# VectorE order in the remote-key stage: sums added after the scans, one norm measurement between two low parts, gains after the last sums

## What was changed

On VectorE the scans of group g + 1 move to the end of group g, ahead of both `add_sums` of group g; `add_sums(g, 0)` now follows them, and the first late tile is measured between the two `add_sums`, the other one after them. The first tile of `NORMED_IN[g]` is measured between the low parts of the turned keys of pair 0 and pair 1. After the last group, the low parts of windows 3 and 4, `add_sums(NG - 1, 1)` and the low part of window 5 stand ahead of `gain_sums(0)`; the low part of window 6 moves ahead of `gain_sums(1)`. On ScalarE `end_soften` (two passes over both pairs) moves ahead of the third tile's root. No instruction is added or removed, and each does the same work.

```diff
--- before.py
+++ after.py
@@ -751,9 +751,9 @@
                     for T in NORMED_IN[g][1:2]:
                         root_x(T)
                     soften_part(g + 1, 1)
+                    end_soften(g + 1)
                     for T in NORMED_IN[g][2:3]:
                         root_x(T)
-                    end_soften(g + 1)
                     for T in NORMED_IN[g]:
                         if T in X_BY_ACT:
                             scale_x(T)
@@ -1011,6 +1011,16 @@
                 x = x_tile[T][0:GR, :]
                 dve.tensor_tensor(x_lo[T][0:GR, :], x, x_hi[T][0:GR, :].bitcast(F32), ALU.subtract).then_inc(x_split_lo, 1)
 
+            def scan_gates(g):
+                dve.wait_ge(soft_step, 6 * (g + 1))
+                if g:
+                    dve.wait_ge(carried, g)
+                else:
+                    dve.wait_ge(set_done, 3)
+                for p in range(NPAIR):
+                    dve.tensor_tensor_scan(er[:, p, 1:GRP + 1], ps[:, z_bank(g, p), 0:GRP], er[:, p, 1:GRP + 1], er[:, p, 0:1],
+                                           ALU.add, ALU.add).then_inc(scanned, 1)
+
             def add_sums(g, p):
                 dve.wait_ge((kx_half, kx_done)[p], g + 1)
                 group = ps[:, 4 + 2 * p:6 + 2 * p, :].rearrange("p b n -> p (b n)")
@@ -1064,18 +1074,16 @@
             dve.tensor_copy(key_shift[:], ps[:, SHIFT_BANK[1], NPAIR * P:NPAIR * (P + 1)]).then_inc(key_shift_set, 1)
             for g in range(NG):
                 tiles = next_tiles(g)
-                dve.wait_ge(soft_step, 6 * (g + 1))
-                if g:
-                    dve.wait_ge(carried, g)
+                if g == 0:
+                    scan_gates(g)
                 else:
-                    dve.wait_ge(set_done, 3)
-                for p in range(NPAIR):
-                    dve.tensor_tensor_scan(er[:, p, 1:GRP + 1], ps[:, z_bank(g, p), 0:GRP], er[:, p, 1:GRP + 1], er[:, p, 0:1],
-                                           ALU.add, ALU.add).then_inc(scanned, 1)
-                for T in NORMED_LATE[g - 1] if g else ():
+                    add_sums(g - 1, 0)
+                for T in NORMED_LATE[g - 1][:1] if g else ():
                     measure_x(T)
                 if g:
                     add_sums(g - 1, 1)
+                    for T in NORMED_LATE[g - 1][1:]:
+                        measure_x(T)
                 else:
                     level_x(GT + 2)
                 for p in range(NPAIR):
@@ -1093,6 +1101,9 @@
                 if g == NG - 1:
                     turn_lo(WINDOWS[0])
                 for p in range(NPAIR):
+                    if p:
+                        for T in NORMED_IN[g][:1]:
+                            measure_x(T)
                     dve.wait_ge(kd_hi, NPAIR * g + p + 1)
                     cols = slice(p * P, (p + 1) * P)
                     dve.tensor_tensor(kd_tok[1][0:GR, :, cols],
@@ -1100,13 +1111,14 @@
                                       kd_tok[0][0:GR, :, cols].bitcast(F32), ALU.subtract).then_inc(kd_lo, 1)
                 if g == NG - 1:
                     turn_lo(WINDOWS[1])
-                for T in NORMED_IN[g]:
+                for T in NORMED_IN[g][1:]:
                     measure_x(T)
                     if T - 1 in X_BY_DVE and T - 1 in NORMED_IN[g]:
                         level_x(T - 1)
-                if g == NG - 1:
-                    turn_lo(WINDOWS[2])
-                add_sums(g, 0)
+                if g < NG - 1:
+                    scan_gates(g + 1)
+            turn_lo(WINDOWS[2])
+            add_sums(NG - 1, 0)
             whole = kx.rearrange("p d (i n) -> p d i n", i=NPAIR)
 
             def gain_sums(p):
@@ -1122,6 +1134,10 @@
                     dve.scalar_tensor_tensor(whole[:, d, p], gains[:, 1, :], side_sums[:, d, p:p + 1], whole[:, d, p],
                                              ALU.mult, ALU.add).then_inc(kx_whole, 1)
 
+            turn_lo(WINDOWS[3])
+            turn_lo(WINDOWS[4])
+            add_sums(NG - 1, 1)
+            turn_lo(WINDOWS[5])
             gain_sums(0)
             dve.wait_ge(kd_summed, NPAIR * NG)
             for d in range(2):
@@ -1129,13 +1145,9 @@
                                   ALU.mult).then_inc(sides_cut, 1)
             dve.wait_ge(sides_cut, 2)
             dve.tensor_reduce(side_sums[:], side_parts[:], mybir.AxisListType.X, ALU.add).then_inc(sides_summed, 1)
-            turn_lo(WINDOWS[3])
-            turn_lo(WINDOWS[4])
             shift_sums(0)
-            turn_lo(WINDOWS[5])
-            add_sums(NG - 1, 1)
+            turn_lo(WINDOWS[6])
             gain_sums(1)
-            turn_lo(WINDOWS[6])
             shift_sums(1)
```

## What the kernel has to compute

```
x = layer_norm(x, ln_in_g, ln_in_b)
proj = x @ w_in                     # gq, gk, gv, gg, glr, nq, nk, nv
# gla_mixer, per direction:
la = log_sigmoid(lr @ w_gate + b_gate) / 16
b = cumsum(la); k_end = k * exp(b_last - b)
u = k_end^T v;  s_next = decay * s + u           # state carried along the sequence
o = intra + q_in @ s_prev
# then neighbourhood attention, w_out, layer_norm, conv-gated MLP, layer_norm
```

## Where the time went without the edit

| | before |
|---|---|
| median of 3 runs | 717.62 us (716.71 to 717.79) |
| profiled execution: time, span of its slowest core | 716.13 us, 714.0 us |
| TensorE busy (matmul) | 669.5 us, 94% of the span |
| VectorE, ScalarE, GpSimd busy | 353.4, 334.1, 350.4 us |
| chain that ended last | TensorE 82%, VectorE 8%, ScalarE 4%, issue 4% |
| spans of the 8 cores | 710.1 to 714.0 us |
| mean granted TensorE clock by core | 0.975 to 0.983 |

### One profiled run, no edit

How to read it: one execution, slowest core, us unless ns; L and a number is a source line. 1 busy time by engine, 2 the same in 40 slices (tenths; PEclk the granted TensorE clock), 3 DMA queues, 4 the chain that set the end, 5 groups by cost and what they waited for, 6 DMA issues and landing times.

```text
span 714.0 us, 9909 instructions; the slowest of 8 cores (710.1 to 714.0 us)
## 1 busy us (share of the span) xinstructions
PE 669.5 (94%) x3906; PEld 570.7 (80%) x3906; DVE 353.4 (49%) x573; ACT 334.1 (47%) x607; POOL 350.4 (49%) x163
## 2 busy tenths in 40 slices
PE   3999999989999999998989996999999999999995
PEld 2778877868878998775656775999999999877763
DVE  5777895693219200015883238366666666400018
ACT  3757767634262522137775232545555455422210
POOL 1356697747234634212004150477777777755640
PEclk9999999999999999996999998899999999999998
DMA  8943200523422213213741401444344443434302
GB/s 227 246 152 79 78 1 2 168 88 114 143 90 90 88 60 118 88 48 99 228 136 59 140 30 58 149 148 148 126 147 141 143 150 121 142 126 143 119 31 79
DMA packets 25264, 81.13 MB, mean 114 GB/s; under 512 B 3469, under 2 KB 4190, under 8 KB 25218
## 3 DMA queue, kind: packets, MB, share of 16 engines
q1 hardware_dynamic: 24886, 80.21, 35.5%
q10 hardware_dynamic: 332, 0.29, 0.2%
HBM read 76.27 MB, written 2.81 MB: 111 GB/s over the span
## 4 chain that ended last, share of the span: by engine, by line
PE 82%; DVE 8%; ACT 4%; issue 4%; DMA 1%; POOLq 0%; POOL 0%; DVEq 0%; SPq 0%; ACTq 0%
PE ps L110 24%; PE ps L112 23%; PE ps L111 23%; PE ps L1390 2%; DVE stats L973 2%; PE ps L1399 1%; PE ps L1400 1%; ACT big L864 1%; PE ps L1716 1%; PE ps L1649 1%; ACT big L873 1%; PE ps L1424 1%; PE ps L1721 1%; DMA big<-in_x_remote 1%; ACT big L882 1%
## 5 line engine op out<-in xcount | busy, mean ns | idle before, releaser
L432 POOL TENSOR_TENSOR w_split<-w_raw,w_split 128x1024 fp32r<-128x1024 f32 x94 | 229.8, 2449 | 193.6 <-ACT w_split L425 193.6
L425 ACT ACTIVATE w_split<-w_raw 128x1024 fp32r<-128x1024 f32 x94 | 99.1, 1054 | 108.0 <-PE ps L112 105.1
L110 PE MATMUL ps<-mid_r,w_split 128*128 128x344 f32 x352 | 113.7, 323 | 2.8 <-DVE mid_r L1341 2.8
L111 PE MATMUL ps<-mid_r,w_split 128*128 128x344 f32 x352 | 113.2, 322 | 0.0
L112 PE MATMUL ps<-mid_r,w_split 128*128 128x344 f32 x352 | 113.1, 321 | 0.0
L110 PE MATMUL ps<-w_split,big_r 128*128 128x512 f32 (+2 forms) x260 | 103.5, 398 | 2.1 <-POOL w_split L432 1.6
L112 PE MATMUL ps<-w_split,big_r 128*128 128x512 f32 (+2 forms) x260 | 102.4, 394 | 0.0
L111 PE MATMUL ps<-w_split,big_r 128*128 128x512 f32 (+2 forms) x260 | 102.3, 393 | 0.0
L110 PEld LDWEIGHTS ps<-mid_r,w_split 128*128 128x128 f32 x352 | 67.0, 190 | 3.1 <-DVE mid_r L1341 3.1
L111 PEld LDWEIGHTS ps<-mid_r,w_split 128*128 128x128 f32 x352 | 67.0, 190 | 0.0
L112 PEld LDWEIGHTS ps<-mid_r,w_split 128*128 128x128 f32 x352 | 67.0, 190 | 0.0
(11 more groups left out here) (212 smaller groups left out, 1308.0 us busy)
## 6 DMA issues: line engine op xcount, KB each, us to landing
w_raw<-in_w_units SPq DMA_DIRECT2D x100, 512.0 KB, 3.3
big<-in_bias SPq DMA_DIRECT2D x24, 304.0 KB, 3.7
big<-in_x_remote SPq DMA_DIRECT2D x9, 448.0 KB
w_split_x<-in_x_window SPq DMA_DIRECT2D x6, 512.0 KB, 12.3
vg_area<-in_x_remote SPq DMA_DIRECT2D x6, 448.0 KB
qk_area<-vg_area SPq DMA_DIRECT2D x4, 344.0 KB, 5.2
gains<-in_ln_g SPq DMA_DIRECT2D x2, 512.0 KB, 5.8
gains<-in_ln_b SPq DMA_DIRECT2D x2, 512.0 KB, 7.0
```

Of the source, the lines that this page charges most:

```text
L110: pe.matmul(out, lh, rh, start=first, stop=False)
L111: pe.matmul(out, lh, rl, start=False, stop=False)
L425: act.activation(w_of(n)[0], raw_of(n), ACT.Copy).then_inc(w_hi, 1)
L432: pool.tensor_tensor(lo, raw_of(n), hi.bitcast(F32), ALU.subtract).then_inc(w_lo, 1)
```

## Expected

TensorE was taken to bound the kernel, busy 94% of the span. Closing five gaps gives 5.39 us, clock and window 6 roughly cancel: 717.6 - 5.4 gives 712.2, stated as 712.0 us, range 710.3 to 714.2.

## On the chip

New time over old: 0.9884, so faster.

| | before | changed |
|---|---|---|
| median | 717.31 us (4 runs) | 709.52 us (4 runs) |
| ratio, 95% interval | | 0.9884 (0.9867 to 0.9901) |
| profiled execution, span of its slowest core | 716.13 us, 714.0 us | 709.47 us, 707.4 us |
| TensorE, VectorE, GpSimd busy | 669.5, 353.4, 350.4 us | 666.5, 358.5, 351.5 us |
| spans of the 8 cores | 710.1 to 714.0 us | 703.5 to 707.4 us |

A forecast was written before the change was run, and what follows sets the result against it.

The forecast's parts named there:

- the five gaps: TensorE's waits on VectorE's order in the stage of the outside tokens, 0.39, 0.98, 1.21, 2.28, 0.53 us; all expected to close.
- the sum of the gaps: Idle times of TensorE's five gaps in the stage of the outside tokens, added as the gain: 5.39 us.
- the clock: Behind the last two gaps, granted clock 0.50 (1.2 GHz); up to about 1.7 us may return on the slowest cores, not surely.
- the late low part: Window 6's low part, now behind the gains and a first-pair shift, may delay the third query-key unit: 0 to 1 us lost.
- The prediction's way to a slower time: GpSimd slows VectorE, window 6 over 3 us late, clock falls, measurement costs 0.5 us per group: 718 to 719 us; slower 0.02.
- the scans' new place: In VectorE's group order, scans no longer wait for an addition of about 2.4 us, closing TensorE's 0.98 us gap at 102.33.

## Review

### Why the five gaps closed as predicted and the gain was larger

**The main cause.** The change took 7.8 us off (717.31 to 709.52) because the five waits of TensorE that hung on VectorE's order in the stage of the outside tokens went, with the low clock behind the longest of them, and nothing new came in their place. From the first of them to the first key matmuls of the core's own tokens TensorE took 77.96 us on core 1 before and 70.07 us after. Two parts add up to it: the order inside the groups, alone worth 3.1 us in the trace and 3.2 us in time (ratio 0.9955), and the order behind the last group, alone worth 3.3 us on the cores that had kept full clock behind the gap there and up to 4.9 us, core 1's figure, on those that had not.

**Right: the five gaps close, and the gain goes through to the end.** Idle times of 0.39, 0.98, 1.21, 2.28 and 0.53 us on core 1 were named, and none is left. The projections behind the stage took 147.02 us before and after, so the rest simply starts earlier.

**Wrong: the sum of the gaps, 5.39 us.** The same stretches of TensorE got shorter by 0.51, 1.19, 1.43 and 3.35 us, 6.5 us in all. The step that failed is taking the idle number in the row as the price of a gap. A matmul's end, as the trace gives it, lies behind the start of the next one when nothing stalls: in the timeline of TensorE before the change, in front of the 0.98 us gap, the first matmul ends at 100.57, and the turns start at 100.41.

```profile
100.18 0.39 PE L112 MATMUL ps<-w_raw_r,w_split 114*128 114x512 f32 x1
100.41 0.94 PE L1390 MATMUL ps<-ident,vg_area 114*128 114x114 f32 x8
```

The eight turns start at 100.41 and end at 101.35, and the next matmul starts at 102.33: 0.98 us of idle time. In the changed kernel the same eight turns start at 101.12 and the matmul behind them at 101.83, which is 0.23 us before the turns' end at 102.06. From start to start it is 1.92 against 0.71 us, so the gap cost 1.21 us. Each gap hides an overlap of 0.1 to 0.3 us in this way, 1.1 us over five. The Trainium skill, "Perfetto Trace Analysis", section "Tensor Engine Instruction (MATMUL, LD_WEIGHTS)", says that a matmul's start is recorded and its end estimated from the instruction's size; the trace agrees, as starts give the cost and ends don't.

**Wrong: the clock and the late low part were set off against each other.** Behind the 2.28 us gap the granted clock stood at 0.50, 1.2 GHz, for 3.4 us on six of eight cores; the prediction gave up to 1.7 us for it, put 0 to 1 us of loss against it for window 6's low part, which now stands behind the gains, and so counted neither. This is the second step that failed: only the first of the two happened, and it was worth 1.5 us on core 1. With the long gap in place (the kernel before, the groups' order alone, the measurement moved alone) 6, 7 and 8 of 8 cores show the half clock there. In the five kernels without that gap, the one with only the order behind the last group among them, none of 40 cores does, and the 23 matmuls from there took 3.62 us on each, against up to 5.14 us before. The slowest core sets the time, and it had the loss. As for window 6, VectorE in the changed kernel did this:

```profile
150.48 3.59 DVE L1128 TENSOR_TENSOR kx_area<-kx_area,gains 128x1024 f32<-128x1024 f32 x2
...
154.47 2.48 DVE L1134 SCALAR_TENSOR_TENSOR kx_area<-gains,side_sums,kx_area 128x1024 f32<-128x1024 f32 x2
156.87 0.68 DVE L1006 TENSOR_TENSOR big_r<-ps,big_r 128x224 fp32r<-128x224 f32 x2
157.47 6.17 DVE L1128 TENSOR_TENSOR kx_area<-kx_area,gains 128x1024 f32<-128x1024 f32 x2
163.56 6.77 DVE L1134 SCALAR_TENSOR_TENSOR kx_area<-gains,side_sums,kx_area 128x1024 f32<-128x1024 f32 x2
```

The low part ended at 157.55, and the third query-key unit starts only after the second one's 24 matmuls from 154.59 on, 0.158 us apart, at 158.48: room of 0.9 us. The prediction's way to a slower time, VectorE's passes on the sums stretching until window 6 comes late, named the right danger and put it too early. The passes did stretch, to 3.1 and 3.4 us each, but behind the last low part; they ended at 170.33, and TensorE turns the sums only at 171.06 us.

With both sizes right the sum reads 6.5 + 1.5 = 8.0 us, which gives 709.3 us beside the 709.5 measured. The lower end of the range was 710.3.

**Two moves close the 0.98 us gap: the scans.** The prediction credited the scans' new place with that gap. With the scans behind the first addition again, and the rest of the change kept, the stretches were the same as in the changed kernel (7.89 us, 6.43 us), so in this change the gap does not hang on it. The move that gives most is that of one tile's measurement for the norm, into VectorE's idle time between the two low parts of the turned keys: alone, on the kernel before, it gave 2.35 of the groups' 3.1 us, and closed the 0.98 us gap too. The reason given was still not false. With the measurement put back behind both low parts, and the new places of the scans, the late tiles and ScalarE's passes kept, the 0.98 us gap also stayed closed; there a first addition of 2.44 us ahead of the scans would by estimate have brought them 1.7 us too late. That kernel gave 1.4 us in the groups. So 2.35 and 1.4 us overlap in the 3.1 us, and the prediction missed that the measurement made the scans' move spare.

The moved measurement makes VectorE's work up to the two additions 1.3 us or more earlier. For the last of the three gaps that is not enough, as TensorE comes earlier by the two gaps that closed: 0.49 us stayed. With the late tiles' and ScalarE's new places that rest goes as well; those two were not tried apart, and the trace only points to the late tile, whose measurement stood right ahead of the addition.

**What core 1 hides.** Its own span fell by 6.6 us, not 7.9. Its loading up to 35 us took 1.2 us longer in the profiled execution of the changed kernel, and two stretches of the attention stage, with low-clock periods of other lengths, took 1.7 us less and 1.9 us more. No run ties these to the change: each differs as much between cores of one execution.

### What to carry to other kernels

Price a gap of TensorE from start to start, against the same pair of instructions where nothing stalls, not by the idle number: here five gaps of 5.4 us were worth 6.5. Look behind each longer gap for half-clock matmuls and add them whole, since the slowest core sets the time. When the order of a helper engine is changed in several places, ask which move fills idle time of that engine; here it gave most of what the groups gave, and made the move that looked like the remedy spare. Take each move away from the whole and try it alone: here the kernel with the scans put back would alone have called their place worthless, and the kernel with the measurement put back shows that it is not.

### What the runs showed of the hardware

The half clock depends on more than the gap's length: with the same idle time of 2.28 to 2.29 us, cores 0, 1, 4, 5, 6 and 7 of the kernel before fell to 1.2 GHz and cores 2 and 3 did not, and 1.59 us before a turn elsewhere, with the measurement put back, brought it down on none of eight cores. The Trainium skill, "TensorE: Matmul & The Clock Gate", section "What's actually happening", says that the gate is set by how busy TensorE has been recently, watched in a free-running window that does not restart with the kernel; the trace is in line with it, as the same gap is punished on some cores and executions and not on others. At that clock matmuls of 344 columns started 0.29 us apart, at 2.4 GHz 0.16 us.

A VectorE pass of 1,024 columns over two SBUF operands (L1128) took 1.23 us at its fastest and 3.1 us as the mean of two. In the slow case GpSimd was splitting weights without a pause (POOL L432, five in a row from 156.09 on, 3.3 us each). In the fast case, the kernel with one gain pass ahead of the windows' low parts, VectorE's pass began at 142.88 us and GpSimd's 0.04 us behind it, and GpSimd's took 3.45 us, where such a pass takes 2.40 us with no such pass of VectorE beside it. The runs did not vary GpSimd's work, so that the two engines hold each other up is argued only.
